# The sample's ff1 as 18 more columns of the prompt's ff1 in phase B's first tile

**Profiler page.** One profiled execution on the slowest core, in us unless ns is written; L12 is line 12 of the kernel. 1 busy time (PEld: TensorE's weight loads), 2 busy tenths in 40 slices (PEclk: granted clock), 3 DMA queues, 4 the chain that ended last, 5 costly groups with the idle time before them and its releaser, 6 DMA issues.

```text
span 802.8 us, 16966 instructions; the slowest of 8 cores (783.9 to 802.8 us)
## 1 busy us (share of the span) xinstructions
PE 727.3 (91%) x6232; PEld 507.2 (63%) x6232; DVE 369.4 (46%) x762; ACT 270.8 (34%) x530; POOL 143.0 (18%) x154
## 2 busy tenths in 40 slices
PE   1453999998899999969999999999999999999996
PEld 0332688765565767755596585684784774865854
DVE  1232567755567675422353353353443433533523
ACT  2142425513233333231243252351451341531521
POOL 5302301535253633301001000000000000000000
PEclk9997999999999999989999999999999999999999
DMA  9999997999888869999030020110200200200001
GB/s 148 153 205 172 205 155 118 170 197 249 175 234 147 234 99 201 187 174 149 2 107 2 26 83 2 53 55 0 106 2 27 79 1 27 80 2 27 28 1 53
DMA packets 46983, 83.05 MB, mean 103 GB/s; under 512 B 2204, under 2 KB 31654, under 8 KB 46902
## 3 DMA queue, kind: packets, MB, share of 16 engines
q0 software_dynamic: 32304, 36.70, 32.9%
q1 hardware_dynamic: 14598, 45.27, 18.4%
HBM read 101.73 MB, written 16.96 MB: 148 GB/s over the span
## 4 chain that ended last, share of the span: by engine, by line
PE 79%; DMA 13%; issue 3%; DVE 2%; POOL 2%; ACT 1%; SPq 0%; DVEq 0%; POOLq 0%; ACTq 0%
PE ps L316 70%; DMA arena<-w_in 5%; DMA arena<-x_p 4%; PE ps L875 3%; DMA arena<-w_s 3%; DVE arena L327 1%; PE ps L436 1%; ACT arena L321 1%; POOL arena L324 1%; DMA mod_scr<-arena 1%; PE ps L714 1%; PE ps L737 1%; PE ps L560 1%; PE ps L556 1%; POOL arena L99 0%
## 5 line engine op out<-in xcount | busy, mean ns | idle before, releaser
L316 PE MATMUL ps<-arena 128*128 128x256 bf16 (+1 forms) x4408 | 636.4, 306 | 13.3 <-issue 6.4
L316 PEld LDWEIGHTS ps<-arena 128*128 128x128 bf16 x4408 | 430.7, 99 | 205.5 <-issue 24.3
L324 POOL TENSOR_TENSOR arena<-arena 128x1 f32<-128x1 f32 (+3 forms) x100 | 108.3, 1085 | 600.0 <-DVE arena L397 465.2
L324 DVE TENSOR_TENSOR arena<-arena 128x256 bf16<-128x256 f32 (+5 forms) x353 | 159.0, 461 | 115.7 <-ACT arena L321 106.1
L321 ACT ACTIVATE arena<-ps,arena 128x256 f32<-128x256 f32 (+1 forms) x320 | 146.9, 471 | 147.2 <-PE ps L316 96.1
L321 ACT ACTIVATE arena<-arena 128x256 f32<-128x256 f32 (+4 forms) x101 | 76.8, 772 | 220.6 <-DVE arena L324 142.9
L324 DVE TENSOR_TENSOR arena<-ps,arena 128x512 f32<-128x512 f32 (+6 forms) x98 | 59.5, 610 | 184.1 <-PE ps L316 132.0
L327 DVE SCALAR_TENSOR_TENSOR arena<-arena 128x256 f32<-128x256 f32 (+4 forms) x118 | 96.0, 822 | 31.1 <-POOL arena L324 23.4
L321 ACT ACTIVATE arena<-ps 128x1024 bf16<-128x1024 bf16 (+5 forms) x56 | 45.7, 820 | 153.8 <-PE ps L436 93.0
L327 DVE SCALAR_TENSOR_TENSOR arena<-ps,arena 128x256 bf16<-128x256 f32 (+1 forms) x64 | 31.0, 484 | 23.7 <-PE ps L316 12.4
L436 PE MATMUL ps<-arena 128*128 128x128 bf16 x256 | 20.3, 233 | 15.6 <-DVE arena L327 15.4
(11 more groups left out here) (88 smaller groups left out, 119.1 us busy)
## 6 DMA issues: line engine op xcount, KB each, us to landing
arena<-x_p SPq DMA_DIRECT2D x32, 512.0 KB, 10.6
arena<-w_ff POOLq DMA_DIRECT2D x16, 1024.0 KB, 24.0
arena<-w_ada POOLq DMA_DIRECT2D x12, 1024.0 KB, 31.5
x_scr<-arena SPq DMA_DIRECT2D x16, 512.0 KB, 7.8
arena<-x_scr SPq DMA_DIRECT2D x16, 512.0 KB, 4.2
y_p<-arena SPq DMA_DIRECT2D x14, 512.0 KB, 2.7
arena<-w_in POOLq DMA_DIRECT2D x5, 1024.0 KB, 61.9
arena<-w_out POOLq DMA_DIRECT2D x2, 1024.0 KB, 91.6
```

What stands on the lines that cost most here:

```text
L316: ins = e.matmul(out, lhsT=l, rhs=r, start=(first and i == 0), stop=(last and i == n - 1))
L324: S.op(eng, lambda e: e.tensor_tensor(out=out, in0=in0, in1=in1, op=op), reads=reads, writes=writes)
```

**Old kernel.**

| what | value |
|---|---|
| time, median of 3 runs | 801.61 us (797.91 to 821.14) |
| the profiled execution, time | 804.34 us |
| its span, slowest core (all cores) | 802.8 us (783.9 to 802.8) |
| PE busy | 727.3 us, 91% |
| DVE busy | 369.4 us, 46% |
| ACT busy | 270.8 us, 34% |
| chain that ended last | PE 79%, DMA 13%, issue 3%, DVE 2% |

**Computes.**

```python
mod = silu(c) @ w_ada + b_ada                  # sh1, sc1, gt1, sh2, sc2, gt2
h = rmsnorm(x, g_mix) * (1 + sc1) + sh1
u, v, bg, cg, hin = split(h @ w_in)
a_out = gelu(u) * chunk_spatial_mix(rmsnorm(gelu(v)))
b_out = bg * conv3(cg * hin)
x = x + gt1 * (concat(a_out, b_out) @ w_out)
h2 = rmsnorm(x, g_ffn) * (1 + sc2) + sh2
x = x + gt2 * (square(relu(h2 @ w_ff1)) @ w_ff2)   # 1024 -> 4096 -> 1024
y = rmsnorm(x, g_final)
```

**Modification.** The sample's own ff1 (`s_ff1`) goes. The 16 modulated sample tokens and the two columns of the shift are written as columns 256 to 273 behind the prompt's columns of phase B's first tile, whose ff1 products then have 274 columns. A reduction on VectorE sums the two shift columns of every chunk to its column of `bF`, which the chunk's Relu waits for; a second Relu on ScalarE puts the chunk's sample columns into `tmpA`, and one square over all 32 chunks follows at the tile's end. To make room, `rowst` shares the bytes of `xbc`, and `hsT` shrinks.

```diff
@@ -238,16 +238,16 @@
     xbc, xbc_b, _ = take("xbc", 128, F32)
-    rowst, rowst_b, _ = take("rowst", 128, F32)
+    rowst, rowst_b = xbc, xbc_b
     blk, blk_b, _ = take("blk", 2, F32)
...
     bF, _, _ = take("bF", 32, F32)
-    bF_b = bufs("bF0", "bF1")
+    bF_b = bufs(*["bF%d" % f for f in range(32)])
     hbs = [take("hb%d" % i, D, BF16) for i in range(2)]
-    hT = [take("hT%d" % i, 8 * TILE, BF16) for i in range(2)] + [hT2]
+    hT = [take("hT%d" % i, 8 * (TILE + 18 * i), BF16) for i in range(2)] + [hT2]
     g1B, g1B_b, _ = take("g1B", D, F32)
@@ -262,7 +262,7 @@
     x1sT, x1sT_b, _ = take("x1sT", 128, F32)
-    hsT, hsT_b, _ = take("hsT", 8 * 18, BF16)
+    hsT, hsT_b, _ = take("hsT", 8 * 16, BF16)
     hsT3 = hsT.rearrange("p (k t) -> p k t", k=8)
@@ -436,19 +436,19 @@
         S.op("pe", fn, reads=[hbb, identb_b], writes=[bkb])
-        act(ht.rearrange("p (k t) -> p k t", k=8)[:, k0:k1, j * 128:(j + 1) * 128],
+        act(h3_of(tl)[0][:, k0:k1, j * 128:(j + 1) * 128],
             psb[:, 0:n * 128].rearrange("p (k t) -> p k t", k=n), AF.Copy, [bkb], [htb])
...
         ht, htb, _ = hT[tl["h"]]
-        return ht.rearrange("p (k t) -> p k t", k=8), htb
+        return ht[:, 0:8 * tl["w"]].rearrange("p (k t) -> p k t", k=8), htb
...
         bk, bkb = next_bank()
-        S.op("pe", mm_group(bk[:, 0:TILE], [(w_in_g[nm][:, k, lo:lo + 128], h3[:, k, :]) for k in range(8)]),
+        S.op("pe", mm_group(bk[:, 0:TILE], [(w_in_g[nm][:, k, lo:lo + 128], h3[:, k, 0:TILE]) for k in range(8)]),
              reads=[htb, win_b[nm]], writes=[bkb])
@@ -609,9 +609,14 @@
         tt("dve", s3(swA), s3(swA), modT[isc][0][:, :, 0:16], ALU.mult, swA_b + [modT[isc][1]], swA_b)
-        tt("dve", hsT3[:, :, 0:16], s3(swA), modT[ish][0][:, :, 0:16], ALU.add, swA_b + [modT[ish][1]], [hsT_b])
+        if ish == 0:
+            dst, dst_b = hsT3, hsT_b
+        else:
+            dst, dst_b = h3_of(tB[0])
+            dst = dst[:, :, TILE:TILE + 18]
+        tt("dve", dst[:, :, 0:16], s3(swA), modT[ish][0][:, :, 0:16], ALU.add, swA_b + [modT[ish][1]], [dst_b])
         if ish == 3:
-            sh_split(3, hsT3, [hsT_b], 16)
+            sh_split(3, dst, [dst_b], 16)
@@ -703,27 +708,8 @@
-    def s_ff1(part):
-
-        bk, bkb = banks[7]
-
-        def fn(e):
-            ins = None
-            for f in range(part * 8, part * 8 + 8):
-                for k in range(8):
-                    ins = e.matmul(bk[:, (f % 16) * 18:(f % 16 + 1) * 18], lhsT=ff1_v[f // 4][:, k, (f % 4) * 128:(f % 4 + 1) * 128],
-                                   rhs=hsT3[:, k, :], start=(k == 0), stop=(k == 7))
-            return ins
-        S.op("pe", fn, reads=[hsT_b] + ff1_b[part * 2:part * 2 + 2], writes=[bkb])
-
-    def s_relu(half):
-        bk, bkb = banks[7]
-        p3 = bk[:, 0:288].rearrange("p (f t) -> p f t", f=16)
-        S.op("dve", lambda e: e.tensor_reduce(out=bF[:, half * 16:half * 16 + 16], in_=p3[:, :, 16:18], axis=AX.X, op=ALU.add),
-             reads=[bkb], writes=[bF_b[half]])
-        t, tb = view(sw[0][2], 256, F32), swA_b + swB_b
-        act(t.rearrange("p (f t) -> p f t", f=16), p3[:, :, 0:16], AF.Relu, [bkb, bF_b[half]], tb)
-        tt("dve", f1Ts[:, half * 256:half * 256 + 256], t, t, ALU.mult, tb, [f1Ts_b])
+    def s_relu():
+        tt("dve", f1Ts, tmpA[:, 0:512], tmpA[:, 0:512], ALU.mult, [tmpA_b], [f1Ts_b])
@@ -783,11 +769,17 @@
         p, o = f // 4, (f % 4) * 128
-        S.op("pe", mm_group(bk[:, 0:TILE], [(ff1_v[p][:, k, o:o + 128], h3[:, k, :]) for k in range(8)]),
+        w = tl["w"]
+        S.op("pe", mm_group(bk[:, 0:w], [(ff1_v[p][:, k, o:o + 128], h3[:, k, 0:w]) for k in range(8)]),
              reads=[htb, ff1_b[p]], writes=[bkb])
+        if w > TILE:
+            S.op("dve", lambda e: e.tensor_reduce(out=bF[:, f:f + 1], in_=bk[:, TILE + 16:TILE + 18], axis=AX.X, op=ALU.add),
+                 reads=[bkb], writes=[bF_b[f]])
         rt, rb = rr[ctr["r"] % 2]
         ctr["r"] += 1
-        act(rt, bk[:, 0:TILE], AF.Relu, [bkb, bF_b[f // 16]], [rb], bias=bF[:, f:f + 1])
+        act(rt, bk[:, 0:TILE], AF.Relu, [bkb, bF_b[f]], [rb], bias=bF[:, f:f + 1])
+        if w > TILE:
+            act(tmpA[:, f * 16:f * 16 + 16], bk[:, TILE:TILE + 16], AF.Relu, [bkb], [tmpA_b])
         tt("dve", f3[:, f, :], rt, rt, ALU.mult, [rb], [f1T_b[f]])
@@ -883,9 +875,9 @@
     NT = SEQ // TILE
-    tA = [dict(kind="A", i=i, row0=i * TILE, x=(2 if i in (1, 3) else 0), h=(0, 1, 2, 0, 1, 0, 1, 0)[i], xr=(4, 2, 4, 2, 4, 2, 2, 2)[i],
+    tA = [dict(kind="A", i=i, w=TILE, row0=i * TILE, x=(2 if i in (1, 3) else 0), h=(0, 1, 2, 0, 1, 0, 1, 0)[i], xr=(4, 2, 4, 2, 4, 2, 2, 2)[i],
                x1b=bufs("x1s_%d_0" % i, "x1s_%d_1" % i)) for i in range(NT)]
-    tB = [dict(kind="B", i=i, row0=i * TILE, x=(2 * i) % 4, h=(i + 1) % 2, x1b=tA[i]["x1b"]) for i in range(NT)]
+    tB = [dict(kind="B", i=i, w=(TILE + 18 if i == 0 else TILE), row0=i * TILE, x=(2 * i) % 4, h=(i + 1) % 2, x1b=tA[i]["x1b"]) for i in range(NT)]
@@ -1201,8 +1193,7 @@
-        lambda: s_ff1(0),
-        lambda: (s_ff1(1), alias_after([f1Ts_b], [xsT_b, zhist_b]), s_relu(0)),
+        None, None,
         lambda: ff1_dma(6),
@@ -1216,6 +1207,8 @@
     alias_after(f1T_b, f1zone_b)
+    alias_after([tmpA_b], [wmT_b, gvB_b])
+    alias_after([f1Ts_b], [xsT_b, zhist_b])
     alias_after([b for _, b in rr], [b for _, b, _ in bT[0:3]])
@@ -1229,7 +1222,6 @@
     alias_after([gfB_b], [b for _, b, _ in tmpx])
-    alias_after([tmpA_b], [wmT_b, gvB_b])
     bcast_load(5, gt1B, gt1B_b)
@@ -1242,7 +1234,7 @@
-    s_jobs = {(0, 6): ncp_out, (0, 9): lambda: s_ff1(2), (0, 13): lambda: (s_ff1(3), s_relu(1)),
+    s_jobs = {(0, 6): ncp_out, (0, 31): s_relu,
               (1, 3): lambda: s_ff2(0), (1, 8): lambda: s_ff2(1), (1, 13): lambda: s_ff2(2), (1, 18): lambda: (s_ff2(3), s_fin1()),
```

**Predicted.** TensorE, busy for 91% of the span, was taken as the bound where the change acts; -7.1 + 2.0 + 3 gave about -2 us, so 799 us, between 791 and 807, with 0.86 for within 2%.

**Effect.** Run time went down by 0.56%.

The changed kernel took 793.89 us, the kernel before, beside it, 798.44 us (medians of 19 runs each): a ratio of 0.9944, 95% interval 0.9928 to 0.9960, or 4.5 us less. Measured once more beside other runs it was 0.9935 (0.9909 to 0.9961). Ratios and means over cores leave out the runs in which the cores of a die took longer at a lower granted clock; the medians hold every run.

What follows compares the result with a forecast made beforehand.

Steps and rivals of the forecast that it cites:

- sum of -2 us: Whole change: -7.1 for removed calls, +2.0 for added columns, +3 for eviction lag, about -2 us.
- The narrow calls: Sample's own ff1 on TensorE: removing four calls of 64 products, 1.78 us each, saves 7.1 us.
- The added columns: Phase B's first tile: 18 columns more on 256 cost 0.06 us in each of 32 chunks, about 2.0 us.
- The eviction loop: Phase B's first tile: reduction, Relu and square run serially, 1.29 us a chunk against 0.93 on TensorE.
- The 3 us: Phase B's first tile: lag from only some 9 chunks behind the standstill shows, costing 3 us.
- up to 9 us: Ahead of ff2's first piece: up to 25 chunks x 0.36 us of eviction lag could show.
- where that stays: Phase B's first tile: if the 6.4 us standstill on issue remains, it hides the lag of chunks ahead of it.
- The strongest way to the other side: Phase B: standstill ends at the same moment, swallowing savings ahead; eviction behind costs 3 us: 804 us; no separate chance given.

Runs made afterwards that it cites:

- phase B's part of the change alone: The changed kernel with the first two s_ff1 calls put back into phase A's last tile as extra work nothing reads: 793.98 us, ratio 0.9961.

**Why the prediction was right in its range and half off in its size.**

The forecast was 799 us, from the 801.6 measured till then and a sum of -2 us, within 791 to 807. The time came out at 793.9, and the gain, measured beside the kernel before, at 4.5 us: the direction and the range were right, the sum was less than half of the gain.

**The main cause.** The sample's 256 narrow products left TensorE, 6.5 us, and cost 4.1 us as columns and in the eviction loop: 2.4 us less, on a core that waits neither for instructions nor for late data (508.95 to 506.51 us from phase A's tile 6 to the end) as in the mean of 16 cores. Each half of the calls shows alone: with the two in phase A left out, the stretch that held them fell from 30.74 to 27.51 us on every core and the kernel measured 0.9968 of its time; with the two in phase B left out, 0.9960. For the other 2 us of the 4.5 the traces show one cause, a standstill that set the slowest core: in both traces of the kernel before, that core stood still in the middle of chunk 16, for 6.4 and 4.2 us, until a late instruction transfer had landed. Four of 16 cores did so, for 0.9 us and more, and with phase B's narrow calls gone none of 40 cores in five traces did. With phase B's part of the change alone an undisturbed core is 0.8 us slower, and the kernel still measured 0.9961. That the standstills are all of this rest is not shown: in the timed runs the mean over all cores fell, too, by 4.3 us.

**The narrow calls: 7.1 us foretold.** That took the timeline's 1.78 us for each call of 64 products, which holds the last product's passage through the pipeline. Two calls are worth 3.23 us, in phase A and, left out of phase B alone, there too (39.23 to 36.00): 6.5 us in all, 25 ns a product. The Trainium skill ("TensorE: Matmul & The Clock Gate", part 1) gives some 25 ns as the least distance of products, however few their columns; these agree.

**The added columns: 2.0 us foretold, about 2.35 measured.** That is the difference between the kernel without narrow calls in phase B (36.00 us) and the changed one with its eviction loop broken up (38.35).

**The eviction loop: rightly seen, with a size that came near by luck.** A turn was put at 1.29 us and took 1.17, against 0.95 a chunk where TensorE sets the pace. Its cost was put at 3 us. It is 0.7 us on the way to ff2 (39.06 against 38.35) and about 1.0 in ff2, whose first piece gets its four banks one turn apart: 1.7 us. The 3 us rested on a standstill that resets the lag and that did not come; without it the forecast let up to 9 us show. On an undisturbed core chunk 25's reduction does begin 5.3 us behind the end of its products (0.1 with the loop broken up). But the lag starts only at chunk 4, since the last w_out group lies ahead of it, and TensorE has six more chunks to work on, 5.7 us at 0.95, before ff2 takes that chunk's bank.

**The step that failed: "where that stays".** The sum took the standstill of 6.4 us as a part of the stretch that remains and hides lag. It was no part of an undisturbed core, and it went. It stood in the middle of a group of eight products (122 came behind it, no multiple of 8), with "issue" as its releaser: no operand was missing, but instructions, as the late transfers show. That no operand was missing could have been read from the row, since a chunk's weights are waited for ahead of its first product. With the lower clock behind it, it had cost one core 9.3 us. So the sum of -2 us is near what an undisturbed core gained, 2.4, with errors of 0.6 and 0.35 us in two terms that the third, 1.3 too large, nearly made up for; what it left out is that the standstill stood on few cores, the slowest among them, which sets the time.

**The strongest way to the other side** had the standstill end at the same moment and swallow what was won ahead, 804 us. It did not occur: 3.23 us of phase A came through. What was given back was smaller, and elsewhere: waits for ff2's weights of up to 3.4 us in the first changed trace, and for the reload of the prompt's rows.

**What stays open.** From phase A's tile 6 to the end, the mean over 16 cores fell by 2.4 us (510.4 to 508.0); the mean over the cores of the timed runs of the second measurement fell by 4.3. The other 2 us are not placed. Either standstills are more frequent in the timed runs than in two traces, or they lie ahead of tile 6, where cores of one kernel arrive between 272 and 285 us and 16 of them can't resolve 2 us. It is not settled how much phase B's part adds to phase A's, either: with phase A's calls alone taken out the kernel took 793.57 us, and the changed one 793.07 and 793.89, each measured beside other runs. Nor is it settled whether the narrow products bring the standstill by their rate or by where they put the edge of an instruction block: with phase A's calls alone taken out, eight cores showed none either.

**What to carry to other kernels.**

Small products that use weights which a large product loads anyway can ride along as more columns: here 256 products at 25 ns, 6.5 us, became about 2.35 us of columns, and 1.7 us of eviction loop took part of the gain. Look first at what the new dependency does to in-order engines: a sum on VectorE ahead of a Relu whose square is on VectorE, too, makes one serial turn of 1.17 us, and issuing the square one chunk later brings 0.95. Where a row shows idle time on issue in the middle of a group of products, look at the instruction queue's transfers and at the other cores, and do not count it as a fixed part of the stretch: here it stood on four cores of 16, and the slowest core sets the time.

**What was not expected.**

- TensorE stood still until its own instructions had come: 16 KB transfers that began 24.6, 25.4, 28.1 and 29.7 us behind the last spatial product instead of 21.3 to 23.6 brought standstills of 0.9, 1.5, 4.2 and 6.4 us, always at the same product.
- Behind the longest of them, 6.4 us in which TensorE did nothing, the granted clock was 0.70 over 8 us, and chunks took 1.71 us (1.2 GHz) instead of 0.87 (2.4 GHz).
- With phase B's part of the change alone an undisturbed core was 0.8 us slower and the kernel some 3 us faster (0.9961). No core stood still; but the mean over all cores fell by 2.2 us, too, which the four standstills of 16 cores don't explain.
